# The last 14 modulation blocks as row sums on VectorE, with outputs on partitions; the first 22 stay on TensorE

### Which function is being tuned?

```python
for i in range(DEPTH):           # DEPTH 2, D 1024, N_MOD 9
    mx = (silu(c) @ w_mod[i] + b_mod[i]).reshape(B, N_MOD, 1, D)   # w_mod[i]: 1024 x 9216
    mz = (silu(c_ctx) @ w_mod[i] + b_mod[i]).reshape(N_MOD, D)
    x = ffn_sublayer(x, mx, 0, ...)      # shift mod[0], scale mod[1], gate mod[2]
    z = ffn_sublayer(z, mz, 0, ...)      # not needed past the attention of layer 1
    ...                                  # conv (layer 0) or attention (layer 1): mod[3..5]
    x = ffn_sublayer(x, mx, 6, ...)      # mod[6..8]
def adaln_in(x, g, shift, scale): return rmsnorm(x, g) * (1 + scale) + shift
def adaln_out(x, y, g, gate, w):  return x + w * gate * rmsnorm(y, g)
```

### What was edited?

`FIRST_DOT = 22`: blocks 22 to 35 no longer run as matmuls. Their 7168 outputs form 56 rows of 128 outputs; the weights of a row are laid on the host with the outputs on partitions and the 1024 inputs along the free axis (512 KB a row, the same number of bytes). Both conditioning vectors are loaded once, broadcast over all partitions, and put through Silu there. One `tensor_tensor_reduce` for each row and vector multiplies and sums on VectorE with the bias as the start value and writes the column of `MOD`. For rows from 112 on (output vectors 5 to 8 of layer 1) the ctx vector is left out, since nothing reads it. So there are 24 x 2 + 32 = 80 row sums. They stand behind the weight splits in stages 9 to 13: 14 in stage 9, 14 in 10, 22 in 11, 14 in 12 and 16 in 13. The rows go through three slots. The products themselves go to `sq`, an existing buffer.

```diff
@@ -135,6 +135,60 @@
+FIRST_DOT = 22
+SLOTS = 3
+DOTS_GU = ((0,) * 22,
+           (0, 1, 1, 0, 0, 0, 1, 0, 1, 1, 0, 0, 0, 1, 1) + (1,) * 7)
+DOTS_CIN = (0,) * 8
+CB_AT = (9, 6)
+DOTS_FROM = (9, 8)
+def make_dots():
+    wanted = [(n, v) for n in range(4 * FIRST_DOT, 4 * MODS) for v in range(2 if n < 4 * 28 else 1)]
+    at, free_after, made_at, place = {}, {}, {}, 0
+    done = 0
+    def fill(key, count, made):
+        nonlocal done
+        here = wanted[done:done + count]
+        if here:
+            at[key] = here
+            for n, v in here:
+                made_at[n] = made
+        done += len(here)
+    for c in FIRST:
+        n, d = c["n"], c["dense"]
+        if c["kind"] == "gu":
+            for k in range(FC):
+                if (n, 2 * k) >= DOTS_FROM:
+                    fill((n, k), DOTS_GU[0 if n == 0 else 1][k], d + 2 * k + 2 + LEAD)
+        elif c["kind"] == "dn":
+            for k in range(FC):
+                if (n, k) >= DOTS_FROM:
+                    fill((n, k), 1, d + k + 1 + LEAD)
+        elif c["kind"] == "cin":
+            for k in range(DC):
+                if (n, k) >= DOTS_FROM:
+                    fill((n, k), DOTS_CIN[k], d + 3 * k + 3 + LEAD)
+    assert done == len(wanted)
+    order = sorted(made_at)
+    loads = {}
+    for i, n in enumerate(order):
+        if i >= SLOTS:
+            loads.setdefault(made_at[order[i - SLOTS]] + 4, []).append(n)
+            assert made_at[order[i - SLOTS]] + 1 < made_at[n]
+    ends, count = {}, 0
+    for n in order:
+        count += 2 if n < 4 * 28 else 1
+        ends[n] = count
+    return at, loads, ends
+DOTS, DOT_LOADS, DOT_END = make_dots()
@@ -293,7 +347,7 @@
             tnc = sb("tnc", [P, DC, T], F32, c1)
-            modraw = sb("modraw", [P, 4, D], F32, c1)
+            modraw = sb("modraw", [P, SLOTS + 2, D], F32, c1)
         with ExitStack() as c1:
@@ -454,6 +508,49 @@
+        cb = modraw[:, SLOTS:SLOTS + 2, :]
+        product = sq[:, :, :].rearrange("p a t -> p (a t)")
+        def dot_slot(n):
+            return (n - 4 * FIRST_DOT) % SLOTS
+        def landed_before(n):
+            return 64 * ((FIRST_DOT - dot_slot(n) + 3) // 4)
+        def mod_dots(dve, key):
+            for n, v in DOTS.get(key, ()):
+                i = n - 4 * FIRST_DOT
+                l, at = n // (NMOD * DC), n % (NMOD * DC)
+                j, part = at // DC, at // DC // 3
+                if v == 0:
+                    if i == 0:
+                        dve.wait_ge(S("cv_ready"), 3)
+                    dve.wait_ge(S(f"mod_landed{dot_slot(n)}"), landed_before(n) + 16 * (i // SLOTS + 1))
+                b = VEC["bmod"] + n
+                vs = 2 if n < 4 * 28 else 1
+                if DOT_END[n] - vs + v:
+                    dve.wait_ge(S("mod_dot"), DOT_END[n] - vs + v)
+                dve.tensor_tensor_reduce(product, modraw[:, dot_slot(n), :], cb[:, v, :], 1.0, vec[:, b:b + 1], ALU.mult,
+                                         ALU.add, MOD[:, l, at, v:v + 1]).then_inc(S("mod_dot"), 1)
+                if at % DC == DC - 1 and v == vs - 1:
+                    dve.wait_ge(S("mod_dot"), DOT_END[n])
+                    g = VEC["g1"] + (l * 6 + 2 * part) * DC
+                    r = slice(j * DC, j * DC + DC)
+                    for w in range(vs):
+                        if j % 3 == 1:
+                            ins = dve.scalar_tensor_tensor(CA[:, l, part, :, w], MOD[:, l, r, w], 1.0, vec[:, g:g + DC],
+                                                           ALU.add, ALU.mult)
+                        elif j % 3 == 2:
+                            ins = dve.scalar_tensor_tensor(CG[:, l, part, :, w], MOD[:, l, r, w],
+                                                           1.0 if part == 1 else 0.5, vec[:, g + DC:g + 2 * DC],
+                                                           ALU.mult, ALU.mult)
+                        elif w == vs - 1:
+                            ins = dve.memset(spare[:, 0:1], 0.0)
+                    ins.then_inc(S("coef_ready"), 2)
         def mod_finish(dve, m):
@@ -542,6 +639,14 @@
+            def load_dot(n):
+                i = n - 4 * FIRST_DOT
+                if i == 0:
+                    sp.wait_ge(S("mod_summed"), FIRST_DOT)
+                elif i >= SLOTS:
+                    sp.wait_ge(S("mod_dot"), DOT_END[n - SLOTS])
+                sp.dma_start(modraw[:, dot_slot(n), :], wrow[i]).then_inc(S(f"mod_landed{dot_slot(n)}"), 16)
             for m in range(4):
@@ -550,10 +655,17 @@
                 load(d)
-                for m in range(4, MODS):
+                for m in range(4, FIRST_DOT):
                     first = max(MOD_UNIT[m - 1] + 8, 0) if m > 4 else 3
                         load_mod(m, d - first)
+                if d == (3 if FIRST_DOT == 4 else MOD_UNIT[FIRST_DOT - 1] + 8):
+                    load_dot(4 * FIRST_DOT)
+                    sp.dma_start(cb, crow).then_inc(S("c_loaded"), 16)
+                    for i in range(1, SLOTS):
+                        load_dot(4 * FIRST_DOT + i)
+                for n in DOT_LOADS.get(d, ()):
+                    load_dot(n)
             for d in range(REACHED["dense"], (REACHED["dense"] + 3) // 4 * 4):
@@ -600,9 +712,9 @@
                 p = c["pos"] + k
-                if p in MOD_POS:
+                if p in MOD_POS and MOD_POS[p] < FIRST_DOT:
                     mod_block(pe, MOD_POS[p])
-                if p - 2 in MOD_POS:
+                if p - 2 in MOD_POS and MOD_POS[p - 2] < FIRST_DOT:
                     mod_turn(pe, MOD_POS[p - 2])
@@ -1223,7 +1335,7 @@
                 p = c["pos"] + k
-                if p - 1 in MOD_POS:
+                if p - 1 in MOD_POS and MOD_POS[p - 1] < FIRST_DOT:
                     mod_evacuate(act, MOD_POS[p - 1])
@@ -1258,6 +1370,9 @@
                 for k in range(FC):
+                    if (c["n"], k) == CB_AT:
+                        act.wait_ge(S("c_loaded"), 48)
+                        act.activation(cb, cb, ACT.Silu).then_inc(S("cv_ready"), 1)
                     act.wait_ge(S("unit_done"), d + 2 * k + 2)
@@ -1719,7 +1837,7 @@
                 p = c["pos"] + k
-                if p - 3 in MOD_POS:
+                if p - 3 in MOD_POS and MOD_POS[p - 3] < FIRST_DOT:
                     mod_finish(dve, MOD_POS[p - 3])
@@ -1761,6 +1879,7 @@
                     position_dve(c, k)
+                    mod_dots(dve, (c["n"], k))
@@ -1768,6 +1887,8 @@
                         position_dve(c, k // 2)
+                    if c["kind"] == "dn":
+                        mod_dots(dve, (c["n"], k))
@@ -1792,6 +1913,7 @@
                     position_dve(c, n)
+                    mod_dots(dve, (c["n"], n))
@@ -2392,7 +2514,12 @@
-    return np.ascontiguousarray(a["w_mod"].reshape(2, 4, 2, P, 18, 512).transpose(0, 4, 1, 3, 2, 5).reshape(MODS, 4, P, D))
+    return np.ascontiguousarray(a["w_mod"].reshape(2, 4, 2, P, 18, 512).transpose(0, 4, 1, 3, 2, 5).reshape(MODS, 4, P, D)[:FIRST_DOT])
+def mod_rows(a):
+    return np.ascontiguousarray(a["w_mod"].transpose(0, 2, 1).reshape(4 * MODS, P, D)[4 * FIRST_DOT:])
@@ -2490,7 +2617,8 @@
         xin=np.ascontiguousarray(np.concatenate([chunked(a["x"][0]), chunked(a["ctx"][0])], 2)),
-        wst=weight_stream(a), wmod=mod_stream(a),
+        wst=weight_stream(a), wmod=mod_stream(a), wrow=mod_rows(a),
+        crow=np.ascontiguousarray(np.broadcast_to(np.stack([a["c"][0], a["c_ctx"]]), (P, 2, D))),
         cvec=np.ascontiguousarray(np.stack([cols(a["c"]), cols(a["c_ctx"])], 2)),
```

More of the change, by code:

```diff
@@ L221, with build @@
 NVEC = vec_columns()
-def build(nc, xin, wst, wmod, cvec, vecs, ctabs, attabs, mixtabs, bup, relb, onehot, out):
+def build(nc, xin, wst, wmod, wrow, crow, cvec, vecs, ctabs, attabs, mixtabs, bup, relb, onehot, out):
     es = ExitStack()
```

### What does the profiler show before the change?

How to read it: one execution, slowest core, us unless ns; L and a number is a source line. 1 busy time by engine, 2 the same in 40 slices (tenths; PEclk the granted TensorE clock), 3 DMA queues, 4 the chain that set the end, 5 groups by cost and what they waited for, 6 DMA issues and landing times.

```text
span 2866.6 us, 59491 instructions
## 1 busy us (share of the span) xinstructions
PE 2796.4 (98%) x23696; PEld 2684.6 (94%) x23696; DVE 1820.9 (64%) x2505; ACT 1341.1 (47%) x1872; POOL 789.2 (28%) x768
## 2 busy tenths in 40 slices
PE   6999999999999999999999999999999999999999
PEld 4999999999999999999987898999889999997999
DVE  4655746687647557566466765665876566488664
ACT  3434434444435444344345444445764444377443
POOL 1322411123304214133001330320743223146330
PEclk9999999999999999999999999999999999999999
DMA  8765666575666756766631454555325555541554
GB/s 304 256 243 205 231 232 209 193 248 193 235 233 204 243 202 209 240 201 230 239 104 60 147 183 154 176 193 184 131 82 186 195 174 184 192 156 60 178 183 152
DMA packets 151712, 546.44 MB, mean 191 GB/s; under 512 B 16688, under 2 KB 20576, under 8 KB 151136
## 3 DMA queue, kind: packets, MB, share of 16 engines
q1 hardware_dynamic: 147632, 534.84, 54.9%
q10 hardware_dynamic: 3888, 8.86, 0.9%
HBM read 541.80 MB, written 1.84 MB: 190 GB/s over the span
## 4 chain that ended last, share of the span: by engine, by line
PE 91%; DVE 5%; ACT 1%; issue 1%; ACTq 1%; DMA 0%; SPq 0%; DVEq 0%
PE ps L410 28%; PE ps L412 28%; PE ps L411 28%; PE ps L437 2%; DVE w_lo L390 1%; PE ps L821 1%; PE ps L805 1%; PE ps L794 1%; ACTq L1558 0%; DVE xT L1952 0%; DVE h_lo L1602 0%; DVE xT L1968 0%; PE ps L889 0%; PE ps L696 0%; DVE m L1967 0%
## 5 line engine op out<-in xcount | busy, mean ns | idle before, releaser
L390 DVE TENSOR_TENSOR w_lo<-raw,w_hi 128x1024 fp32r<-128x1024 f32 x874 | 1135.4, 1315 | 634.5 <-ACT w_hi L382 632.1
L410 PE MATMUL ps<-h_hi,w_hi 128*128 128x256 f32 (+1 forms) x4928 | 1405.8, 285 | 24.3 <-DVE h_lo L1602 12.2
L412 PE MATMUL ps<-h_hi,w_lo 128*128 128x256 f32 (+1 forms) x4928 | 1393.8, 283 | 0.0
L411 PE MATMUL ps<-h_lo,w_hi 128*128 128x256 f32 (+1 forms) x4928 | 1388.5, 282 | 0.0
L382 ACT ACTIVATE w_hi<-raw 128x1024 fp32r<-128x1024 f32 x874 | 894.4, 1053 | 515.5 <-PE ps L412 514.5
L410 PEld LDWEIGHTS ps<-h_hi,w_hi 128*128 128x128 f32 x4928 | 929.9, 189 | 45.2 <-issue 25.2
L412 PEld LDWEIGHTS ps<-h_hi,w_lo 128*128 128x128 f32 x4928 | 947.9, 192 | 0.0
L411 PEld LDWEIGHTS ps<-h_lo,w_hi 128*128 128x128 f32 x4928 | 932.2, 189 | 0.8
L2266 POOL CAST u_hi<-ut 128x256 fp32r<-128x256 f32 (+1 forms) x258 | 234.3, 908 | 1370.4 <-DVE ut L1760 787.1
L410 PE MATMUL ps<-u_hi,w_hi 128*128 128x256 f32 (+1 forms) x2064 | 588.4, 285 | 0.2 <-DVE ut L1654 0.2
L411 PE MATMUL ps<-u_lo,w_hi 128*128 128x256 f32 (+1 forms) x2064 | 581.2, 282 | 0.0
(11 more groups left out here) (317 smaller groups left out, 1761.7 us busy)
## 6 DMA issues: line engine op xcount, KB each, us to landing
raw<-wst SPq DMA_DIRECT2D x874, 512.0 KB, 3.4
modraw<-wmod SPq DMA_DIRECT2D x132, 512.0 KB, 5.3
headraw<-wmod SPq DMA_DIRECT2D x12, 512.0 KB, 10.0
mtab<-mixtabs ACTq DMA_DIRECT2D x2, 1673.5 KB, 7.1
xT<-xin ACTq DMA_DIRECT2D x2, 1024.0 KB, 23.6
atab<-attabs ACTq DMA_DIRECT2D x1, 1024.0 KB, 6.2
out<-xT SPq DMA_DIRECT2D x1, 1024.0 KB, 4.8
skew<-sqb ACTq DMA_DIRECT2D x1, 768.0 KB, 3.3
```

The costliest lines, as they stand in the source:

```text
L390: dve.tensor_tensor(w_lo[:, s, :], raw[:, s, :], w_hi[:, s, :], ALU.subtract).then_inc(S("lo_ready"), 1)
L410: pe.matmul(psum, wh, hi, start=start, stop=False)
L411: pe.matmul(psum, wh, lo, start=False, stop=False)
L412: return pe.matmul(psum, wl, hi, start=False, stop=stop)
```

### How fast was the old version?

| what | value |
|---|---|
| median of 3 runs | 2871.25 us |
| runs | 2867.46 to 2873.09 us |
| span of the profiled execution | 2866.6 us |
| PE busy | 2796.4 us (98%) |
| DVE busy | 1820.9 us (64%) |
| ACT busy | 1341.1 us (47%) |
| POOL busy | 789.2 us (28%) |
| granted clock of TensorE, mean | 0.995 of full speed |
| moved by DMA | 546.44 MB, mean 191 GB/s, 304 GB/s in the busiest of 40 slices |
| modulation loads | 132 + 12 of 512 KB |

### What did the forecast say?

The prediction took TensorE to bound the kernel in the stages changed: 2871 us, less 29 for the blocks leaving it, plus 3 for tight places and the start burst, gives 2845 us, with 2838 to 2860 us in 8 of 10 cases.

### Faster or slower?

The kernel now needs 1.1% less time.

The changed kernel takes 2838.88 us (median of 4 runs, 2836.27 to 2841.62) against 2870.36 us of the kernel before, measured with it (median of 4 runs, 2867.46 to 2873.09): 31.5 us less, a ratio of 0.9891 with a 95% interval of 0.9879 to 0.9903.

What follows compares the result with a forecast made beforehand.

Steps and rivals of the forecast that it cites:

- what leaves TensorE shortens the time one for one: From 776 to 1233 us TensorE is always busy, so work leaving it shortens the span; fitting VectorE work is free.
- a block costs 2.07 us of TensorE, 29 us in all: Each of 14 modulation blocks: 1.84 us for sums plus 0.23 us for turning, 29 us leaving TensorE.
- a row sum takes 1.35 to 1.45 us and 80 of them fit beside the splits: Row sums of 1024 columns total 112 us of VectorE; down-stage units take about 2.75 us against 2.85 of TensorE.
- the tight places: Down stages with a sum behind each split, the last at some 370 GB/s; with the start burst, 3 us charged.
- The burst at the start: Loading the two conditioning vectors adds a burst of loads at the start, covered by the same 3 us charge.
- The way to the other side: Down stages: late splits make TensorE wait, 0.7 us over for 52 units, 36 us, 2878 us; slower by over 0.2%: 0.03.

### Why was the prediction right?

Main cause: the kernel is bound by TensorE in these stages, and the 14 modulation blocks were 2.27 us of TensorE each, 31.8 us in all; VectorE took their work in time that it had idle. With the sums kept on VectorE and only the blocks' matmuls put back on TensorE the kernel took 2864.7 us instead of 2838.9, and so 25.8 of the 31.5 us came back.

- That what leaves TensorE shortens the time one for one: right. Between two norm sums of TensorE that all the kernels have, with eight blocks between them before, the distance fell from 393.55 to 376.86 us, and to 375.36 us with the row sums cut to 32 columns. The latter is 2.27 us for each block.
- That a block costs 2.07 us of TensorE, 29 us in all: a little too small, the term that was mis-sized. 1.84 us for its 16 matmuls and 0.23 us for the transposes held. Left out was the first product of the main stream behind a block's sums, 0.32 us in the chain instead of 0.12. With these 0.20 us a block costs 2.27 us, and 14 of them 31.8 us; the blocks' matmuls, put back without their transposes, cost 2.05 us each.
- That a row sum takes 1.35 to 1.45 us and 80 of them fit beside the splits: right in effect, and the size was on the high side. A sum took 1278 ns with its 81 ns accumulator read hidden at the end. In the densest down stage VectorE was busy for 55 of 62 us and TensorE for all 62. Cutting every sum to 32 columns took 81 us of VectorE's work away and left the time at 2838.7 us.
- That 3 us would be lost to the tight places, mostly to loads in the last down stage with sums: the place was right, the size was 1.5 us, and the reason was half right. It was said to be the traffic, some 370 GB/s against 304 in the busiest slice before. But with the sums cut to 32 columns 354 GB/s passed in that stage, and TensorE had no gap. With whole sums it was a loop. A sum frees a slot, and the next row load lands 6.8 us after its issue, instead of 4.3 us in the stages from 850 to 1150 us. Three slots so carry three rows in one turn of 9.6 us, against 8.4 us of TensorE for three units. Five such turns used up the lead of the splits once, and TensorE stood for 1.05 us. With half the rate of sums in that stage the gap was gone. The 1.5 us is read from single executions; the medians, 2838.9 us against 2838.7 with short sums and 2837.8 with half the rate, lie within the spread. The burst at the start, rows and conditioning vectors together, cost TensorE nothing that the records show: it was busy for all 62 us of the down stage in which they were loaded.
- The sum was 2871 - 29 + 3 = 2845 us; with the measured terms it is 2871 - 31.8 + 1.5 = 2841 us, and the measured median was 2838.9 us, with runs between 2836.3 and 2841.6. What is left is of the size of the runs' spread. Both terms were off to the same side, so the time came out 6 us below the forecast, hardly above the lower end of its range of 2838 to 2860 us.
- The way to the other side, VectorE over its share in every down stage: it did not come about, but it was real. With every row sum done twice the kernel took 2882.1 us, slower than before the change, and TensorE waited for weight splits, some 10 us in each of two down stages and 2 to 3 us in each of two gate-up stages. The room was for one sum per unit, not two.

### What carries over to other kernels?

Where one engine is busy for all of a stretch and another for half of it, move small work across and price it on both sides: what leaves counts in full, with the slower product behind it, and what comes counts nothing until its engine's time per unit of work exceeds that of the bound engine. Work that out per stage, not from the share over the span: here VectorE was busy for 67% of the span, and a second set of sums still cost 43 us. And where work is moved its loads move too. The number of slots times TensorE's time per unit (3 x 2.8 = 8.4 us here) must exceed the load's landing time in that stage plus the work from one landing to the next issue (6.8 + 2.8 = 9.6 us here). Where it does not, each turn eats into the lead of the splits.

### What did the runs show of the hardware that was not expected?

- The first full-width product after a group of matmuls with two output rows in each of four groups of 32 partitions took 0.32 us in the chain against 0.12 in the stream, with and without the transposes and loads. The first product after TensorE had waited 1.05 us for a weight split took 0.39 us.
- A fused multiply and row sum over 1024 f32 columns from SBUF took 1278 ns, 52 ns above a plain subtraction of the same size (1226), and reading its accumulator (81 ns) cost almost nothing beside it: two sums and a split together took 3.67 us.
- A row load of 512 KB landed in 6.8 us (median) while the core moved 326 GB/s, and in 5.5 us with short sums, while it moved 354 GB/s: the rate alone did not set the landing time.
- TensorE's granted clock was 1.00 in every profiled execution between the two norm sums, but it dipped elsewhere, and not at the same places. In the changed kernel's execution it was 0.97 from 1410 to 1470 us, and one run of 16 norm matmuls took 3.66 us instead of 3.45. The execution with short sums had 1.00 in that stretch and 0.94 from 630 to 660 us, and the one with double sums 0.98 from 1410 to 1470 us. Behind the second norm sum, where neither differs, the changed kernel took 1605.6 us and the one with short sums 1603.1. So the whole spans of two executions differ by 2 to 3 us for reasons that are not the change's, and effects of that size are better read between two such marks.
